# The residual rows of a fused decoder layer are read back during the merge of its branches

### Which function is being tuned?

```python
xp = layer_norm(x_prompt, ln_in_g, ln_in_b)
# mixing_sublayer: three branches o_a, o_b, o_m and their gates
g = jax.nn.sigmoid(gates).reshape(B, T, N_BRANCH, D_MODEL)
merged = (g[:, :, 0] * (o_a @ p['p_a']) + g[:, :, 1] * (o_b @ p['p_b'])
          + g[:, :, 2] * (o_m @ p['p_m']))
hp = merged @ p['w_o']
xp = layer_norm(ALPHA * xp + hp, ln1_g[l], ln1_b[l])
xp = layer_norm(ALPHA * xp + hier_moe(xp, *moe_w), ln2_g[l], ln2_b[l])
```

### What does the change do?

The two transfers that read `x0` back into `x1` are issued right behind the load of the second half of the output weights (`wo[1]`), and so ahead of the loads of merge columns 4 to 7. Before, they stood behind the wait for the merge's end, with a wait for the scratch writes. That wait is gone from this place; an earlier one in the same program waits for a higher count of the same semaphore.

```diff
                 merge_load(q + 2, q)
             sp.wait_ge(s["oa_ready"], 1)
             sp.dma_start(wo[1], wov[:, :, 512:1024]).then_inc(s["out_in"], 16)
+            sp.dma_start(x1[:, 0:NT, :], X["x0"][0:T, :].rearrange("(t p) d -> p t d", p=P)).then_inc(s["xback_in"], 16)
+            sp.dma_start(x1[0:B, NT, :], X["x0"][T:N, :]).then_inc(s["xback_in"], 16)
             for q in range(2):
                 sp.wait_ge(s[f"gate_spill{q}"], 16 * (N_GATE // 2 + 1))
             with sp.Fori(2, KD // 2) as i:
                 for q in range(2):
                     merge_load(i * 2 + q, q)
 
             sp.wait_ge(s["merged"], KD + 2)
-            sp.wait_ge(s["spilled"], 16 * Q)
-            sp.dma_start(x1[:, 0:NT, :], X["x0"][0:T, :].rearrange("(t p) d -> p t d", p=P)).then_inc(s["xback_in"], 16)
-            sp.dma_start(x1[0:B, NT, :], X["x0"][T:N, :]).then_inc(s["xback_in"], 16)
 
             wg, wu, wd = I["e_gate"], I["e_up"], I["e_down"]
             sp.dma_start(eg[0], wg[0]).then_inc(s["ew0g_in"], 16)
```

### What does the profiler show before the change?

The page is one execution under the profiler, slowest core; times in us unless marked ns, Lnnn a source line. Parts: engine busy times, 40 slices in busy tenths (PEclk is TensorE's granted clock), DMA queues, the critical chain, the costliest instruction groups (busy, mean ns, idle before and its releaser), DMA issues.

```text
span 1283.1 us, 22031 instructions
## 1 busy us (share of the span) xinstructions
PE 1129.1 (88%) x9307; PEld 779.2 (61%) x9307; DVE 497.2 (39%) x937; ACT 227.7 (18%) x414; POOL 86.8 (7%) x87
## 2 busy tenths in 40 slices
PE   7999989998989999999999997999877777777776
PEld 4888857777678888877864544555444444444432
DVE  5544441775647567334334473111111111111117
ACT  5000010335430121021102111121111111111100
POOL 0400000000000000000000000111111111111100
PEclk9999989999999999998999999999999999999998
DMA  9542122122220112062546068999999999999985
GB/s 346 208 142 99 66 89 67 51 73 74 58 71 27 42 52 61 27 214 96 208 164 264 23 256 331 416 421 424 421 422 423 424 423 423 425 422 422 423 337 204
DMA packets 53466, 293.14 MB, mean 228 GB/s; under 512 B 9980, under 2 KB 12094, under 8 KB 41723
## 3 DMA queue, kind: packets, MB, share of 16 engines
q1 hardware_dynamic: 48210, 283.55, 56.5%
q0 software_dynamic: 5184, 8.54, 1.8%
HBM read 277.12 MB, written 24.23 MB: 235 GB/s over the span
## 4 chain that ended last, share of the span: by engine, by line
PE 59%; DMA 29%; DVE 6%; ACT 3%; issue 2%; DVEq 1%; SPq 0%; POOLq 0%; ACTq 0%
PE psum L737 57%; DMA arena<-in_e_up 26%; PE psum L742 3%; DVE arena L1610 3%; DVE arena L1613 2%; ACT arena L1355 2%; DMA arena<-scratch_x,arena 1%; DMA arena<-scratch_x 1%; DMA arena<-in_w_mem_kv 0%; DMA arena<-in_w_in 0%; ACT arena L1373 0%; ACT arena L1386 0%; DMA scratch_sv<-arena 0%; DMA scratch_ya<-arena 0%; DVE arena L2315 0%
## 5 line engine op out<-in xcount | busy, mean ns | idle before, releaser
L737 PE MATMUL psum<-arena 64*64 64x64 f32 (+12 forms) x8800 | 1065.2, 336 | 131.4 <-DMA arena<-in_e_gate 31.5
L737 PEld LDWEIGHTS psum<-arena 64*64 64x64 f32 (+5 forms) x8800 | 725.6, 150 | 446.9 <-issue 232.4
L1610 DVE TENSOR_TENSOR arena<-arena,psum 128x256 f32<-128x256 f32 (+4 forms) x199 | 100.7, 509 | 406.2 <-PE psum L737 263.7
L1355 ACT ACTIVATE arena<-psum 128x512 f32<-128x512 f32 (+11 forms) x130 | 76.5, 613 | 591.2 <-PE psum L737 365.4
L1610 DVE TENSOR_TENSOR arena<-arena 128x512 f32<-128x512 f32 (+14 forms) x208 | 157.5, 771 | 33.1 <-PE psum L737 9.1
L742 PE MATMUL psum<-arena 128*128 128x128 f32 (+5 forms) x507 | 73.5, 278 | 11.6 <-DVE arena L1610 3.3
L2377 POOL DMA_INDIRECT arena<-scratch_x,arena x32 | 32.8, 1024 | 725.8 <-DVE arena L2232 479.1
L742 PEld LDWEIGHTS psum<-arena 128*128 128x128 f32 (+5 forms) x507 | 54.1, 145 | 45.2 <-issue 32.9
L1610 DVE TENSOR_TENSOR arena<-psum,arena 128x256 f32<-128x256 f32 (+4 forms) x85 | 47.2, 565 | 57.4 <-PE psum L737 56.9
L2261 DVE COPY arena<-arena 128x1 uint32 (+1 forms) x32 | 4.9, 154 | 149.0 <-PE psum L737 149.0
L1584 ACT ACTIVATE arena<-psum 128x256 f32<-128x256 f32 x32 | 12.3, 383 | 220.2 <-PE psum L737 220.2
(11 more groups left out here) (119 smaller groups left out, 187.2 us busy)
## 6 DMA issues: line engine op xcount, KB each, us to landing
arena<-in_e_gate SPq DMA_DIRECT2D x32, 2048.0 KB, 36.1
arena<-in_e_up SPq DMA_DIRECT2D x32, 2048.0 KB, 36.5
arena<-in_e_down SPq DMA_DIRECT2D x20, 2048.0 KB, 37.5
arena<-in_e_down SPq DMA_DIRECT2D x44, 512.0 KB, 34.9
arena<-in_w_in SPq DMA_DIRECT2D x24, 512.0 KB, 4.4
arena<-in_w_in SPq DMA_DIRECT2D x11, 1024.0 KB, 5.0
scratch_gates<-arena SPq DMA_DIRECT2D x24, 260.0 KB, 4.4
arena<-scratch_gates SPq DMA_DIRECT2D x8, 780.0 KB, 4.7
```

What stands on the lines that cost most here:

```text
L737: return pe.matmul(out, a, b, start=start, stop=stop)
L1355: return act.activation(out, a, ACT.Copy)
L1610: return v.tensor_tensor(out, a, b, op)
```

### How long did it take before?

| what | value |
|---|---|
| time, median of 3 runs | 1291.75 us |
| span of the profiled execution | 1283.1 us |
| TensorE (PE) busy | 1129.1 us, 88% |
| VectorE (DVE) busy | 497.2 us, 39% |
| ScalarE (ACT) busy | 227.7 us, 18% |
| chain that ended last: TensorE | 59% |
| chain that ended last: DMA | 29%, of which the experts' up weights 26% |
| chain that ended last: DMA `arena<-scratch_x` | 1% |

### What was predicted before the run?

The prediction took TensorE to set the pace in the merge. Plus 4.8 (stall), plus 2 (half clock), less 1.6 (wait), less about 1 (spared half clock) made plus 4.2 us: 1295.9 us, range 1290.8 to 1299.0.

### Faster or slower?

The kernel needs nearly the same time, 0.4% more.

The kernel with the early read takes 1295.88 us (median of 20 runs, 1291.28 to 1298.74), against 1290.78 us for the kernel before (20 runs, 1285.63 to 1293.67). The ratio is 1.004, with a 95% interval of 1.0031 to 1.005: slower by 5.1 us by the medians, and by 4.0 to 6.5 us by the interval.

What follows compares the result with a forecast made beforehand.

Steps and rivals of the forecast that it cites:

- The stall before column 4: Merge, between columns 3 and 4: the early read delays column 4's operands by about 5.4 us, so TensorE stands about 4.8 us.
- The half clock behind the stall: Merge, after TensorE's idle before column 4: TensorE runs at half clock for a while, costing about 2 us.
- The wait removed at the merge's end: VectorE's first residual step: 8.62 us idle on the read, mostly hidden behind the sample rows' product; gain about 1.6 us.
- The half clock spared there: At 684 to 686 us, behind a short TensorE idle: half clock may go, up to 1.7 us gained, about 1 counted.
- The sum: Whole kernel: plus 4.8, plus 2, less 1.6, less about 1, which is plus 4.2 us.
- That the shift reaches the end nearly whole: Behind the merge: routing, gathers and the experts' weight stream follow this chain, so nearly all the plus 4.2 us reaches the end.
- transfers that share the engines so that column 4 still lands in time: Merge: no stall, only the gains remain, 1288.6 us; no chance of its own (within 0.2% 0.29, faster 0.13).

### Why was the prediction right on the cause, and where its sizes were off?

The main cause of the measured slowdown (ratio 1.004, 1.0031 to 1.005) is the place of the residual read in the sync engine's transfer queue. It stands ahead of the operands of merge column 4, which had half a microsecond to spare. They land 5.52 us later, and TensorE stands for 5.12 us. With the same read placed behind the last column's operands, columns 4 to 7 take 35.10 us, as in the kernel before (35.11), and the kernel is faster than it: 0.9976 (0.9961 to 0.999).

- **The stall before column 4.** The prediction took 2.1 MB at 385 GB/s, 5.4 us of delay, less a margin of half a microsecond, and wrote 4.8 us (the difference is 4.9). The trace has 5.52 us of delay and 5.12 us of stall; with half of the rows at the early place they were 2.43 us and 2.02 us. The full delay is what the read's 2.13 MB take at 386 GB/s, so the queue was in effect served in order here. The Trainium skill, in "DMA: Bandwidth & Descriptors", section "Queues, rings and completion order", says that on each DMA engine descriptors are consumed in ring order. The trace agrees, as the delay grew with the bytes that stood ahead.
- **The half clock behind the stall.** The prediction put about 2 us on it and pointed to an earlier stretch of the same trace. Columns 4 to 7 took 42.16 us, which is 35.11 plus the stall of 5.12 plus 1.93 us. The size was a guess that came out: the earlier stretch was at half clock for some 6.8 us (587.0 to 593.9 us, begun 2.5 us after an idle of 0.79 us), while behind the stall half clock lasted some 3.4 us, half as long.
- **The wait removed at the merge's end.** The prediction saw that the 8.62 us of waiting were nearly all hidden behind the decode rows' product, and allowed 1.6 us. From the merge's last sum to the first residual step it went from 9.33 to 7.99 us: 1.34 us. The prediction had taken the start of the next tile's weights for the end of that product; the product ended a little later: it takes 7.08 us in the trace of the change and VectorE follows 0.13 us behind it, which from its start at 665.71 us in the kernel before gives 672.9 instead of 672.69.
- **The half clock spared there.** This is the term that was most mis-sized. The prediction said up to 1.7 us and counted about 1. It came back whole: from the first to the second residual step it went from 17.02 to 15.33 us, 1.69 us, as TensorE's idle before the transposes fell from 1.57 to 0.24 us. The kernel with the read behind the last column shows the same (15.34 us), with an idle of 0.24 us too; the one that reads the rows twice, early and at the old place, and so still waits, does not (17.03 us, idle 1.30 us).
- **The sum.** Predicted were plus 4.8, 2, less 1.6, less 1: plus 4.2 us. By the trace it is plus 5.12 and 1.93, less 1.34 and 1.69: plus 4.0 us. The runs say 5.1 us (4.0 to 6.5). The misses partly cancel: the stall was 0.3 us longer than predicted, the two gains together 0.4 us larger. That the predicted 1295.9 us meets the measured 1295.88 is partly chance: it was added to the 1291.75 us of three runs, where 20 runs of the kernel before gave 1290.78.
- **That the shift reaches the end nearly whole.** The runs fit this: in all four changed kernels the sum of the three stages (merge columns 4 to 7, the first residual step, the second) lies within the measured interval, for the change at its lower edge. It is not shown stage by stage. From the second residual step to the end, the trace of the change takes 595.3 us, against 591.8 in the kernel before, 592.3 with the read behind the last column, 592.3 with the rows read twice and 593.7 with half of them early. Of the change's extra 3.5 us, 2.4 came between the last expert's product and the final norms, where TensorE was granted 0.50 and then 0.66 of the clock (1259.66 to 1263 and 1263 to 1267 us) and the kernel before 1.00. The 4.0 and the 3.5 us make 7.5, more than the 6.5 us at the top of the runs' interval, so not all of it is the change's usual cost. Whether the 1 us between 4.0 by the trace and 5.1 by the runs is a part of it is open; no run isolated it.

The way by which it might not have been slower, transfers that share the engines so that column 4 still lands in time, was not what happened: column 4's operands came 5.52 us late, and with the rows read both at the early place and at the old one TensorE again stood, for 5.01 us. The 1288.6 us given for that way do not quite follow from the gains that the sum counted, 1.6 and about 1 us under 1291.75, which make 1289.2.

The Trainium skill, "DMA: Bandwidth & Descriptors", section "Rules for kernel authors", advises issuing a transfer early and waiting for it late. The runs bear that out where nothing urgent stood behind the read (0.9976), and not at the place that the change chose (1.004).

### What carries over to other kernels?

An early prefetch is priced by what stands behind it in the queue: take each later transfer's slack (when it landed against when it was needed) and compare it with the prefetch's bytes over the rate in that stretch. A long wait in the waits list is worth only what remains when the next releaser is put in its place; here 8.62 us of waiting were worth 1.34 us, and 1.69 us more in TensorE's clock. Where one place in the queue is too early, look for the first place behind the last transfer with a deadline: that one cost nothing and gave both.

### What did the runs show of the hardware?

The half clock behind a stall did not follow the stall's length. An idle of 2.02 us, with half of the rows early, cost 1.93 us of slower matmuls behind it (39.06 less 35.11 less 2.02), and one of 5.12 us cost the same 1.93. That is why half the bytes did not cost half as much. One of 5.01 us, with the rows read twice, cost 2.90: there the clock fell while TensorE still stood (0.85 on average over the stall), and 0.50 to 0.54 was granted for the next 5.5 us, where the change had 3.4 us of half clock. Nor does the length of an idle alone tell whether the clock falls. An idle of 1.57 us before the transposes was followed by 0.50 of the clock in the kernel before; the one of 1.61 us at the merge's end, about 15 us earlier in the same trace, was not, as the granted clock from 664 to 680 us was 1.00.
